# Weight loads in 1 MB units with 8 KB rows: a decoder layer step on eight cores

**Trace summary.** How to read it: one execution, slowest core, us unless ns; L and a number is a source line. 1 busy time by engine, 2 the same in 40 slices (tenths; PEclk the granted TensorE clock), 3 DMA queues, 4 the chain that set the end, 5 groups by cost and what they waited for, 6 DMA issues and landing times.

```text
span 946.8 us, 10552 instructions; the slowest of 8 cores (939.9 to 946.8 us)
## 1 busy us (share of the span) xinstructions
PE 824.0 (87%) x3502; PEld 522.2 (55%) x3502; DVE 663.0 (70%) x774; ACT 581.5 (61%) x677; POOL 47.1 (5%) x92
## 2 busy tenths in 40 slices
PE   6979898799999998988868789898889888788894
PEld 4647776588876855445445455554445435343442
DVE  5479499879789778698878767555655555665554
ACT  1478876867668868476676555555555444554442
POOL 2000000000000000010400011111011000000000
PEclk9989999999999999799989889989998999999898
DMA  9999999999999999999999999999999999999990
GB/s 273 331 326 332 299 299 281 302 292 301 308 306 327 325 334 324 300 316 320 331 320 336 326 333 321 333 327 332 329 329 332 326 331 327 322 339 318 338 322 30
DMA packets 82086, 295.85 MB, mean 312 GB/s; under 512 B 9221, under 2 KB 10006, under 8 KB 82032
## 3 DMA queue, kind: packets, MB, share of 16 engines
q1 hardware_dynamic: 80560, 290.26, 94.9%
q0 software_dynamic: 1472, 4.91, 1.5%
HBM read 292.45 MB, written 2.69 MB: 312 GB/s over the span
## 4 chain that ended last, share of the span: by engine, by line
DMA 45%; PE 31%; DVE 12%; ACT 7%; issue 3%; SPq 1%; ACTq 0%; DVEq 0%
DMA raw<-in_w 45%; DVE w_lo L1068 8%; PE dbank L592 7%; PE dbank L593 6%; ACT w_hi L847 4%; PE dbank L589 3%; PE tbank L710 2%; PE dbank L650 2%; PE dbank L651 2%; PE dbank L652 2%; PE g L796 1%; PE g L692 1%; PE g L689 1%; ACT y_all L1004 1%; DVE dec L1158 1%
## 5 line engine op out<-in xcount | busy, mean ns | idle before, releaser
L1068 DVE TENSOR_TENSOR w_lo<-raw,w_hi 128x1024 fp32r<-128x1024 f32 x468 | 557.7, 1222 | 239.1 <-ACT w_hi L847 234.0
L847 ACT ACTIVATE w_hi<-raw 128x1024 fp32r<-128x1024 f32 x468 | 480.4, 1055 | 245.1 <-DMA raw<-in_w 183.5
L592 PE MATMUL dbank<-w_hi,act_s 128*102 128x512 f32 x576 | 251.9, 437 | 23.2 <-DVE w_lo L1068 22.3
L593 PE MATMUL dbank<-w_lo,act_s 128*102 128x512 f32 x576 | 235.4, 409 | 0.0
L592 PEld LDWEIGHTS dbank<-w_hi,act_s 128*102 128x102 f32 x576 | 100.1, 174 | 88.0 <-DVE w_lo L1068 36.7
L592 PE MATMUL dbank<-w_hi,big 128*102 128x512 f32 (+1 forms) x256 | 113.4, 443 | 29.4 <-DVE w_lo L1068 28.3
L593 PEld LDWEIGHTS dbank<-w_lo,act_s 128*102 128x102 f32 x576 | 100.6, 175 | 35.1 <-issue 5.2
L593 PE MATMUL dbank<-w_lo,big 128*102 128x512 f32 (+1 forms) x256 | 103.6, 405 | 0.0
L592 PEld LDWEIGHTS dbank<-w_hi,big 128*102 128x102 f32 (+1 forms) x256 | 44.0, 172 | 81.9 <-DVE w_lo L1068 55.1
L589 PE MATMUL dbank<-raw,act_s 128*102 128x512 f32 x192 | 88.3, 605 | 0.0
L589 PE MATMUL dbank<-raw,big 128*102 128x512 f32 x128 | 58.0, 596 | 0.0
(11 more groups left out here) (248 smaller groups left out, 585.9 us busy)
## 6 DMA issues: line engine op xcount, KB each, us to landing
raw<-in_w SPq DMA_DIRECT2D x544, 512.0 KB, 12.6
raw<-in_w_vs SPq DMA_DIRECT2D x4, 512.0 KB, 9.3
z<-in_s POOLq DMA_DIRECT2D x4, 512.0 KB, 10.8
out_gla_s<-z POOLq DMA_DIRECT2D x4, 512.0 KB, 9.4
x_pre<-in_x_pre SPq DMA_DIRECT2D x4, 480.0 KB, 9.5
x_own<-in_x_own SPq DMA_DIRECT2D x1, 304.0 KB, 3.0
out_y<-on SPq DMA_DIRECT2D x4, 72.0 KB, 1.7
mask_core<-in_masks POOLq DMA_DIRECT2D x1, 260.5 KB, 8.3
```

The costliest lines, as they stand in the source:

```text
L592: nc.tensor.matmul(bank[0:n, :], tokens[:, kt, :], hi[:, cols], start=first, stop=False)
L593: ins = nc.tensor.matmul(bank[0:n, :], tokens[:, kt, :], lo[:, cols], start=False, stop=last)
L847: nc.scalar.activation(w_hi[:, p % PARTS, :], raw[:, hf % RAW, :], ACT.Copy).then_inc(hi_ready, 1)
L1068: tt(w_lo[:, hf % RAW, :], raw[:, hf % RAW, :], w_hi[:, p % PARTS, :].bitcast(F32), ALU.subtract)\
```

**Old kernel.**

- time, median of 3 runs: 939.25 us (935.91 to 971.61)
- profiled execution, its own time: 948.62 us
- its span, slowest core: 946.8 us (all cores 939.9 to 946.8)
- busy: PE, DVE, ACT, POOL: 87%, 70%, 61%, 5%
- bytes moved, mean rate: 295.85 MB, 312 GB/s
- chain that ended last: DMA 45%, PE 31%, DVE 12%, ACT 7%

**Computes.**

```
h = layer_norm(x)
cb, cc, cx, q, k, v, g, a1, ga, gb = split(h @ w_in)          # D_MODEL = 2048
y_a = cb * short_conv(cc * cx)
o, gla_new = gated linear attention of q, k, v over 4 heads (DK = 256, DV = 512)
y_b = rms_norm(o) * silu(g)
h = layer_norm(ALPHA * h + (sigmoid(ga) * y_a + sigmoid(gb) * y_b) @ w_o)
y = layer_norm(ALPHA * h + square(relu(h @ w1)) @ w2)          # D_FF = 8192
```

**Patch.** A unit is laid out in HBM as 128 rows of 8 KB (both halves of a partition side by side) and comes in one transfer of 1 MB. `raw` and `w_lo` have 8 unit places in the stead of 15 half places; the wait for older transfers (`UNDERWAY`) is gone, so that only a free place holds a load back. Whoever uses a half waits for its whole unit; the last unit of all still comes in two halves, each with a semaphore of its own. At the start all of `x_pre` is issued ahead of the first unit. To make room, tiles are laid over others: the prompt's state goes out head by head through two places, and `mixed` lies where state values are no longer used.

```diff
-RAW = 15
-UNDERWAY = 8
+PLACES = 8
+def wait_landed(engine, landed, last_landed, hf):
+    if hf == 2 * len(UNITS) - 1:
+        engine.wait_ge(last_landed, 16)
+    else:
+        engine.wait_ge(landed[hf // 2 % PLACES], 16 * (hf // 2 // PLACES + 1))
...
-            raw = sb("raw", [P, RAW, HALF])
+            raw = sb("raw", [P, PLACES, 2, HALF])
-        w_lo = sb("w_lo", [P, RAW, HALF], F32R)
+        w_lo = sb("w_lo", [P, PLACES, 2, HALF], F32R)
...
-            def load_half(hf):
-                n, half = hf // 2, hf % 2
-                if hf >= RAW:
-                    sp.wait_ge(half_done, hf - RAW + 1)
-                if hf >= UNDERWAY:
-                    old = hf - UNDERWAY
-                    sp.wait_ge(landed[old % RAW], 16 * (old // RAW + 1))
+            def load_unit(n):
+                if n >= PLACES:
+                    sp.wait_ge(half_done, 2 * (n - PLACES) + 2)
                 kind, j, i = UNITS[n]
-                source = w_vs[2 * j + half, :, :] if kind == "VS" else w[2 * SHARED_OF[kind, j, i] + half, :, :]
-                sp.dma_start(raw[:, hf % RAW, :], source).then_inc(landed[hf % RAW], 16)
+                source = w_vs[j, :, :, :] if kind == "VS" else w[SHARED_OF[kind, j, i], :, :, :]
+                to = raw[:, n % PLACES, :, :]
+                if n == len(UNITS) - 1:
+                    sp.dma_start(to[:, 0, :], source[:, 0, :]).then_inc(landed[n % PLACES], 16)
+                    sp.dma_start(to[:, 1, :], source[:, 1, :]).then_inc(last_landed, 16)
+                else:
+                    sp.dma_start(to, source).then_inc(landed[n % PLACES], 16)
...
             for i in range(4):
                 sp.dma_start(x_pre[:, 4 * i:4 * i + 4, :], x_pre_in[:, 4 * i:4 * i + 4, :]).then_inc(x_landed[i], 16)
-                if i % 2 == 1:
-                    load_half(i // 2)
+            load_unit(0)
+            load_unit(1)
...
-                    act.wait_ge(landed[hf % RAW], 16 * (hf // RAW + 1))
+                    wait_landed(act, landed, last_landed, hf)
...
                     act.wait_ge(state_full, j + 1)
-                    nc.scalar.activation(s_out[:, j, :], g[2][0:VC, 0:DK], ACT.Copy).then_inc(s_out_ready, 1)
+                    if j >= 2:
+                        act.wait_ge(sp_stored[j % 2], 16 * (j // 2))
+                    nc.scalar.activation(s_out[:, j % 2, :], g[2][0:VC, 0:DK], ACT.Copy).then_inc(s_out_ready, 1)
...
-                elif kind == "state" and j == HEADS - 1:
-                    pool.wait_ge(s_out_ready, HEADS)
-                    pool.dma_start(gla_p[:, :, :], s_out[:, :, :]).then_inc(sp_stored, 16)
+                elif kind == "state":
+                    pool.wait_ge(s_out_ready, j + 1)
+                    pool.dma_start(gla_p[:, j, :], s_out[:, j % 2, :]).then_inc(sp_stored[j % 2], 16)
...
-    out = np.empty((len(SHARED), 2, P, HALF), np.float32)
+    out = np.empty((len(SHARED), P, 2, HALF), np.float32)
```

More of the change, by code:

```diff
@@ L253, in build @@
         par = sb("par", [P, P_ALL])
[L255 to L270, removed]
         ident = sb("ident", [P, P])
@@ L317, in build @@
             rows_own = sb("rows_own", [OWN, D])
+            mixed = sb("mixed", [P, 2, SLAB])
             scope.pop()
@@ L323, in build @@
             root = sb("root", [P, PRE])
+            wa1_sb = sb("wa1_sb", [P, KT, RANK])
+            wa1_parts = sb("wa1_parts", [P, KT, 2 * RANK], F32R)
+            wa2_sb = sb("wa2_sb", [2 * RANK, HD * P])
+            a1 = sb("a1", [2 * RANK, COLS])
             scope.pop()
@@ L333, in build @@
         ktok_own = sb("ktok_own", [TOK, HEADS, DK])
-        qz = sb("qz", [P, HD, TOK])
-        att_pre = sb("att_pre", [PH, 2, HQ])
+        o_base = sb("o_base", [P, DV])
+        o_t = o_base[0:TOK, :]
+        o_sq = sb("o_sq", [TOK, DV])
+        att_own = sb("att_own", [OWN, HQ])
+        att_pre = sb("att_pre", [PH, 2, HQ])
+        qz = sb("qz", [P, HD, TOK])
+        with ExitStack() as middle:
+            scope.append(middle)
+            s_out = sb("s_out", [VC, 2, DK])
+            scope.pop()
+        on = sb("on", [P, KT, TOK])
         att_seq = sb("att_seq", [TOK, HEADS, TOK])
@@ L339, in build @@
         rs = sb("rs", [TOK, 1])
-        on = sb("on", [P, KT, TOK])
         cst = sb("cst", [P, KT, HALO])
@@ L379, in build @@
         g = [bank(f"g{i}") for i in range(4)]
-        landed = [sem(f"landed{i}") for i in range(RAW)]
+        landed = [sem(f"landed{i}") for i in range(PLACES)]
+        last_landed = sem("last_landed")
         hi_ready = sem("hi_ready")
@@ L398, in build @@
         s0_stored = [sem(f"s0_stored{i}") for i in range(2)]
-        sp_stored = sem("sp_stored")
+        sp_stored = [sem(f"sp_stored{i}") for i in range(2)]
         tail_stored = sem("tail_stored")
@@ L522, in _ @@
                 sp.dma_start(wa2_sb[RANK * part:RANK * (part + 1), :], wa2[:, :]).then_inc(gate_landed, 16)
-            for hf in range(2, 2 * len(UNITS)):
-                load_half(hf)
+            for n in range(2, len(UNITS)):
+                load_unit(n)
             for n in range(NJ):
@@ L545, in parts @@
                 pe.wait_ge(lo_ready, p + 1)
-                return w_hi[:, p % PARTS, :], w_lo[:, (2 * n + half) % RAW, :]
+                return w_hi[:, p % PARTS, :], w_lo[:, n % PLACES, half, :]
             def dense_bank(kind, j):
@@ L580, in slab_unit @@
                     if native(unit):
-                        pe.wait_ge(landed[hf % RAW], 16 * (hf // RAW + 1))
+                        wait_landed(pe, landed, last_landed, hf)
                     else:
@@ L588, in slab_unit @@
                         if native(unit):
-                            ins = nc.tensor.matmul(bank[0:n, :], tokens[:, kt, :].bitcast(F32), raw[:, hf % RAW, cols],
+                            ins = nc.tensor.matmul(bank[0:n, :], tokens[:, kt, :].bitcast(F32), raw[:, unit % PLACES, half, cols],
                                                    start=first, stop=last)
@@ L845, in split_high @@
                         act.wait_ge(half_done, SPLIT[p - PARTS] + 1)
-                    act.wait_ge(landed[hf % RAW], 16 * (hf // RAW + 1))
-                    nc.scalar.activation(w_hi[:, p % PARTS, :], raw[:, hf % RAW, :], ACT.Copy).then_inc(hi_ready, 1)
+                    wait_landed(act, landed, last_landed, hf)
+                    nc.scalar.activation(w_hi[:, p % PARTS, :], raw[:, n % PLACES, half, :], ACT.Copy).then_inc(hi_ready, 1)
             for item in PLAN:
@@ L970, in _ @@
                     act.wait_ge(mix_full, j + 1)
-                    act.wait_ge(sp_stored, 16)
                     if j >= 2:
@@ L1023, in _ @@
                         t = turned(act, of, j)
+                        for n in range(2):
+                            act.wait_ge(sp_stored[n], 16 * (HEADS // 2))
                         nc.scalar.activation(on[:, ST * j:ST * (j + 1), :], t[:, :, 0:TOK], ACT.Sigmoid).then_inc(sg_ready, 1)
@@ L1067, in split_low @@
                     dve.wait_ge(hi_ready, p + 1)
-                    tt(w_lo[:, hf % RAW, :], raw[:, hf % RAW, :], w_hi[:, p % PARTS, :].bitcast(F32), ALU.subtract)\
+                    tt(w_lo[:, n % PLACES, half, :], raw[:, n % PLACES, half, :], w_hi[:, p % PARTS, :].bitcast(F32), ALU.subtract)\
                         .then_inc(lo_ready, 1)
@@ L1496, in _ @@
                         .then_inc(hid_ready, 1)
-            pool.wait_ge(sp_stored, 16)
             for s in range(2):
+                pool.wait_ge(sp_stored[s], 16 * (HEADS // 2))
                 pool.wait_ge(s0_stored[s], 16 * (HEADS // 2))
@@ L1503, in weight_units @@
 def weight_units(w_in, w_o, w1, w2):
-    out = np.empty((len(SHARED), 2, P, HALF), np.float32)
+    out = np.empty((len(SHARED), P, 2, HALF), np.float32)
     def tile(a):
-        return a.reshape(2, -1, P, a.shape[1]).transpose(0, 2, 1, 3).reshape(2, P, HALF)
+        return a.reshape(2, -1, P, a.shape[1]).transpose(2, 0, 1, 3).reshape(P, 2, HALF)
     matrix = {"wo": w_o, "up": w1, "down": w2}
@@ L1519, in weight_units @@
             out[n] = tile(w_in[rows, base[kind] + j * SLAB:base[kind] + (j + 1) * SLAB])
-    return out.reshape(2 * len(SHARED), P, HALF)
+    return out
 def state_units(w_in, c):
     cols = w_in[:, WV:WV + HEADS * DV].reshape(2, KT // 2, P, VU, HEADS // VU, NCORES, VC)[:, :, :, :, :, c, :]
-    return np.ascontiguousarray(cols.transpose(3, 0, 2, 1, 4, 5)).reshape(2 * VU, P, HALF)
+    return np.ascontiguousarray(cols.transpose(3, 2, 0, 1, 4, 5)).reshape(VU, P, 2, HALF)
 def core_masks(first):
```

**Outcome.** Faster: a run takes 0.93% less time than it did.

The kernel after takes 931.21 us (median of 5 runs, 930.8 to 931.55), before 939.25; the ratio is 0.9907, 95% interval 0.9896 to 0.9918. So it is 0.9% faster, some 8 us.

What follows compares the result with a forecast made beforehand. Computing engines were to bound the kernel to about 430 us, then the weight stream. 939 - 13 (faster stream) + 1 (later start) = 927 us, put at 925 with some weight on a larger gain in rate; range 902 to 942.

Steps and rivals of the forecast that it cites:

- What bounds the kernel: Whole kernel: computing engines set the pace to about 430 us, the weight stream from 430 to 925 us.
- the moved tiles and the state's stores: Tiles laid over others and the stores of the prompt's state: claimed to lie off the path, no time put down.
- Queue depth gives nothing: Weight stream from 430 us: more places or a deeper queue give nothing in themselves.
- Rows and transfers, named together: Weight stream from 430 us: 1 MB transfers and 8 KB rows, half as many rows and completions, might quicken it; 13 us.
- The rate before, 328 GB/s: Stretch from 430 to 925 us of the kernel before: 495 us at 328 GB/s, 162 MB moved.
- The rate after: Second stretch: taken as 337 GB/s, 2.7% more, so 482 us and 13 us gained.
- bounds of nothing and 45 us gained: Second stretch: nothing gained if HBM alone limits; at most it falls to some 450 us, 45 us gained.
- a price of whole units at the start only: Kernel start: a user waits for a whole unit, 0.5 MB more adds 1.6 us, of which part carries through.
- The rate of 351 GB/s that was quoted beside the sum: Second stretch: half of the skill's 702 GB/s per pair would make it 462 us; no row shows that rate.

**Why the forecast time held, and which terms of the sum were off.**

**What bounds the kernel: right.** It said that the computing engines set the pace up to about 430 us, and the weight stream from there on. On cores with a granted clock above 0.92 both kernels begin the last merge of the attention at 448.6 us in the median, so the first half gave nothing, and the moved tiles and the state's stores cost nothing there that shows in the median, as forecast. The cores after spread more widely, though, from 444.4 to 453.4 us (448.1 to 449.2 before), and the slowest core of the profiled execution, 929.0 us, is the one that began at 453.4. The whole gain came behind the merge, where the DMA share is 1.00.

**Queue depth gives nothing: right.** With the deep queue taken back (4 MB underway, rows of 8 KB) the rate from 500 to 880 us stayed at 340 GB/s; with the limit taken from the kernel before, the time changed by a ratio of 0.9971 (0.9916 to 1.0025).

**Rows and transfers, named together: it is the row.** The prediction left open whether the row of 8 KB or the transfer of 1 MB, with fewer completions, would make the stream faster. The main cause of the measured 0.9% is the length of a row. With 1 MB transfers but rows of 4 KB the rate was 332 GB/s, the same as with 512 KB transfers and rows of 4 KB, and the gain was gone (ratio to before 1.0047, 0.9992 to 1.0102). With rows of 2 KB, 4 KB and 8 KB the rates are 319, 332 to 333 and 340 GB/s. For one of 16 engines that is 102.7, 197 and 385.5 ns a row (16 x 2048 bytes / 319 GB/s, and so on). From 2 to 4 KB a row takes 94 ns more, from 4 to 8 KB 188 ns more: the same price per byte, with about 8.5 ns beside it that a row costs at each of these lengths. The 2 KB point was forecast from the other two (320 GB/s) before it ran. The Trainium skill, "DMA: Bandwidth & Descriptors", "Why small descriptors are slow (HBM only)", tells of a fixed overhead per packet on trn2, worked out there for a descriptor of 256 bytes. The rates here agree with a fixed part, at rows of 2 to 8 KB too.

**The rate before, 328 GB/s: the step that failed.** It was read from an execution of 948.62 us, while the gain was taken off the median of 939.25. In a second profile of the same kernel all eight cores ran at 332 to 333 GB/s; why all eight ran at 329 to 330 in the first one stays open. The rate after was put at 337 GB/s and came to 340; so the gain in rate, forecast as 2.7%, was 2.4%, which is 11 us of some 467 us of stream, where 13 were put down. That the two lie so close is partly luck: the 337 was chosen between bounds of nothing and 45 us gained, with no row for the price of a row, and the error in the rate before was met by one of nearly the same size in the rate after.

**The end of the stream: a term that was missing.** The prediction looked for a price of whole units at the start only, 1.6 us; ScalarE's first half did land 1.4 us later (32.01 against 30.64 us), and by the last merge that no longer shows in the median. But whole units have a price at the end too. The last unit is multiplied straight from `raw`, and TensorE must first finish the unit ahead of it, whose two halves now land together. From ScalarE's start on these two halves to TensorE's start on the last unit it takes 4.5 us (907.42 to 911.93); in the second profile of the kernel before, where only one half was left, it took 3.4 us (916.80 to 920.18). So from the last landing to the end of a core's span it takes 17.6 to 17.7 us on seven of eight cores (16.8 on the eighth), against 16.4 to 16.5 us before: 1.1 us given back.

The terms, as medians of the cores with a granted clock above 0.92 (five in that profile, eight after): from the start of the last merge to the last landing 469.0 us before and 458.2 us after, 10.8 us less. Of this some 11 us are the rate and 1 us is that 0.3 MB less were left to carry at the merge; against them, the transfer engines were idle for 3.9 us in this stretch where it was 1.9 us before. With the 1.1 us behind the landing, the spans differ by 8.7 us (933.9 and 925.2 us), which is the measured 0.9%.

How much the idle engines at the end cost is not settled. On one core after, the share of busy transfer engines fell from 0.94 to 0.08 between 900 and 909 us, on another from 0.98 to 0.24 within 4 us, as steeply as before. The idle time from the merge to the last landing is 1.1 to 6.3 us on the cores after, 1.6 to 4.3 us in the second profile of the kernel before, and 2.2 to 6.8 us in its first one. No run changed the last transfers alone. What whole units cost in all is shown by the run with 1 MB transfers in rows of 4 KB, with the queue and the tiles of the kernel after: at the rate of the kernel before it took 2.6 us more (938.6 against 936.0 us, medians of the spans of cores with a clock above 0.92, over all executions). The forecast was 925 us in a range of 902 to 942, and 931.21 came.

**The rate of 351 GB/s that was quoted beside the sum: not met.** The Trainium skill, "DMA: Bandwidth & Descriptors", "iDMA fabric — 4 AXI ports for 8 engines, asymmetric across TPBs", has 702 GB/s for a pair of cores with rows of 4 KiB. The same row length gave 332 to 333 GB/s for a core here, with all eight streaming. The Trainium skill, "HBM Reference", "Specifications (TRN2)", names about 358 GB/s as a core's share when both cores of a pair stream. Here 8 KB rows reached 340 GB/s.

What stays open: whether the 8.5 ns of a row are spent in the transfer engines or at HBM, whether a shorter row costs as much when the unit's layout in HBM stays as it is (the two changed together in every run), and whether 16 KB rows would bring more. By the line through the three points they would run at 344 GB/s, an estimate that was not tried.

**What to carry to other kernels.**

Where the DMA share is 1.00 and rows are some KB long, ask for the price of a row: change its length alone and read the rate, since neither more bytes per transfer nor a deeper queue moved it here. Look at how the stream ends too: a coarser unit leaves more work behind its landing (1.1 us of a gain of 8 here). Read several cores before one core's end is taken for the kernel's: idle time there went from 1.1 to 6.3 us in one execution. And before a rate from one profile goes into a sum, hold that execution's own time against the median: here 1% between them was as much as the whole gain.

**What was not expected of the hardware.**

Splitting each 1 MB unit into two transfers by partitions, 0 to 63 and 64 to 127, took the kernel from 931 to 1204.54 us (1106.08 to 1248.94): each half is issued right behind the other, all engines show as busy (share 1.02), and yet the rate was 224 to 231 GB/s for some 250 us on end; later in the same execution it was 244 to 332 GB/s. Two transfers split by columns, each over all 128 partitions, as in the kernel before, ran at 332 GB/s. For those 250 us half of the partitions at a time seem to reach about half of the paths into the local memory; why the rate rose later is open, and no second run tried it.
